# Softmax attention of a hybrid layer: two heads of a row block in one place, alternating between halves of the partitions, three units' last values deferred

## The chip, the cores and the metric

The kernel runs on one core of a Trainium2 chip, as one launch. The metric is the device time of that core in microseconds (us). TensorE does the matmuls (rows named PE) and loads their weights (PEld), VectorE is DVE, ScalarE is ACT, GpSimd is POOL; SP only issues transfers.

## What is computed

One layer of a streaming encoder: 512 tokens of a new stream (prompt) and 64 tokens of a running one (sample), width 2048. After a norm, one input projection feeds four mixers; their outputs are joined, projected back and added, and a SwiGLU block follows. The mixer that the change touches is the softmax attention with forget gates ("fox"), 8 heads of 64:

```python
h = _rms(x, pr['ln1'])
(..., c_q, c_k, c_v, c_f, c_g, ...) = _split_in(h @ pr['w_in'])
...
fq = _rms(fs(c_q), pr['fox_q_norm']) * (FOX_HEAD_DIM ** -0.5)
fk = _rms(fs(c_k), pr['fox_k_norm'])
K = jnp.concatenate([fox_k, fk], axis=1);  V = jnp.concatenate([fox_v, fv], axis=1)
cum = jnp.cumsum(jnp.concatenate([fox_lf, flf], axis=1), axis=1)
# per head, keys s <= t:  softmax(q k^T + cum_t - cum_s) @ v
yc = o.reshape(b, T, GROUP_W) * jax.nn.sigmoid(c_g)
```

The prompt's queries go in four row blocks of 128 (block tb sees 128 (tb + 1) keys); the sample's 64 queries see 128 cached keys and 64 new ones.

## The kernel before

Phase 1 is the input projection, in 53 blocks of 128 columns, each in two halves. A half is 48 matmuls (8 tiles of the contraction, three products of high and low parts, two token halves of 288 columns) that accumulate in `pair[0]` or `pair[1]`. Weights stream in by SP, ACT makes their high part `w_hi` three halves ahead (`hi_half`), POOL the low part `w_lo`; after a block ACT moves the sums out (`evacuate`).

The mixers' own work is cut into units and stages, which a list made at build time (`ORDER`) puts between the halves. All engines walk the same list; each engine's queue runs in program order. The attention has four units (n = 0 to 3, two heads each) of nine stages, 0 to 8. While unit n runs, the projection of the next unit's four columns (cq, ck, cv, cg) passes; behind unit 3 the last mixer's columns pass.

- Stage 0: ACT squares q and k; it also stores the previous unit's result (`store_y`, a DMA from ACT's queue) and for that waits on `y_done`, which DVE tells after the unit's last multiplication.
- Stages 1 and 2: TensorE sums the squares (`block_ones`), ACT and DVE make the normed q and k, TensorE transposes k and v.
- Stage 3: the scores of items 0 and 1.
- Stages 4 to 8: ten items per unit, `FOX_ITEMS`: items 0 and 1 are the sample of head 0 and head 1, items 2 to 9 the prompt's row blocks 0 to 3, both heads in turn. Item i uses score bank i % 2 of `pair[2]` and the buffers `fx_ex[i % 2]` and `fx_pt[i % 2]`; head 0 lies on partitions 0 to 63 and head 1 on 64 to 127.

An item goes through six steps: scores on TensorE (a bias product `fx_ch`,`cum_t`, then q k^T over 64 partitions, then the causal mask through `maskneg`), the row maximum on DVE, the exponential with its row sum on ACT, the division on DVE, transposes on TensorE to `pair[3]` (columns 512 and up, one place for all items), a copy to `fx_pt` on ACT, and at last the values on TensorE (`fox_output`), whose result has 64 partitions: the head's half of `pair[3]`. In an fp32 product every matmul stands twice in the trace (two passes).

`fox_item(n, i)` issues on TensorE: values of item i - 1, transposes of item i, scores of item i + 2. A stage s of 4 to 8 has two items (`FOX_STEPS`): the even one stands in the middle of the half ahead of the stage (`middle`, after 4 of its 8 tiles), the odd one behind that half. The last values, of item 9, follow the transposes of item 9 at once. In unit 3 two stages (6 and 8) have no half ahead of them.

Of the kernel before, what the change touches and what calls it, by code (L numbers as in the profile page):

```python
# [12 lines left out]
P = 128  # L13
# [241 lines left out]
def fox_middle(after):  # L255

    if after[:2] == ("stage", "fox") and after[3] in FOX_STEPS:
        return after[2], FOX_STEPS[after[3]][0]
    return None


def hybrid_layer(nc, a, o):
# [4 lines left out]
    with ctx:  # L267
# [494 lines left out]
        def _(pe):  # L762
# [3 lines left out]
            def gemm_half(value, at, h, dst, inputs_of=None, middle=None, tokens=(0, 1)):  # L766
# [5 lines left out]
                for k in range(8):  # L772
                    if k == 4 and middle:
                        fox_item(*middle)
# [158 lines left out]
            def fox_scores(n, i):  # L933
                base = 10 * n
                hh, tb = FOX_ITEMS[i]
                pb = 64 * hh
                if i >= 2:
                    pe.wait_ge(S["fx_expd"], base + i - 1)
                bank = pair[2][:, 512 * (i % 2):512 * (i % 2) + 512]
# [4 lines left out]
                q = fx_q[pb:pb + 64, t_0:t_0 + m_]  # L944
                mm(bank[0:m_, 0:keys], cum_t[0:104, q0:q0 + m_], fx_ch[hh][0:104, k0:k0 + keys], True, False)
                if tb < 4:
                    mm(bank[0:m_, 0:keys], q, fx_k[pb:pb + 64, 0:keys], False, False)
                else:
                    mm(bank[0:m_, 0:PAST], q, fx_kc[pb:pb + 64, :], False, False)
                    mm(bank[0:m_, PAST:keys], q, fx_k[pb:pb + 64, t_0:t_0 + m_], False, False)  # L950
                r = slice(0, P) if m_ == P else slice(pb, pb + NS_TOK)
                mm(bank[0:m_, keys - m_:keys], ident_r[r, r], maskneg[r, r], False, True
                   ).then_inc(S["fx_score"], 1)
# [15 lines left out]
            def fox_output(n, i):  # L969
                base = 10 * n  # L970
                hh, tb = FOX_ITEMS[i]
                pb = 64 * hh
                pe.wait_ge(S["fx_ptd"], base + i + 1)
                pt = fx_pt[i % 2]
                if tb < 4:
                    if i == 2:
                        pe.wait_ge(S["fx_osd"], n + 1)
                    out = pair[3][pb:pb + 64, tb * P:(tb + 1) * P]
                    for b in range(tb + 1):
                        m = mm(out, fx_v[:, b, pb:pb + 64], pt[:, b * P:(b + 1) * P], b == 0, b == tb)  # L980
                else:
                    out = pair[3][pb:pb + 64, 0:NS_TOK]
                    mm(out, cache_v[:, P * n + pb:P * n + pb + 64], pt[:, 0:NS_TOK], True, False)
                    m = mm(out, fx_v[0:NS_TOK, 4, pb:pb + 64], pt[0:NS_TOK, NS_TOK:2 * NS_TOK], False, True)
                m.then_inc(S["fx_pv"], 1)

            def fox_item(n, i):


                if i > 0:  # L990
                    fox_output(n, i - 1)
                fox_transposes(n, i)
                if i + 2 < 10:
                    fox_scores(n, i + 2)

            def fox(n, s, u):
# [11 lines left out]
                elif s == 3:  # L1008
# [3 lines left out]
                    fox_scores(n, 1)  # L1012
                if s in FOX_STEPS:
                    fox_item(n, FOX_STEPS[s][1])
                    if s == 8:
                        fox_output(n, 9)
# [18 lines left out]
            middle = None  # L1035
            for task, after in zip(ORDER, ORDER[1:] + [("end",)]):
                if task[0] == "half":
                    _, n, h = task
                    middle = fox_middle(after)
# [4 lines left out]
                else:  # L1044
                    _, kind, n, s, u = task
                    if kind == "fox" and s in FOX_STEPS and not middle:
                        fox_item(n, FOX_STEPS[s][0])
                    mixers[kind](n, s, u)
                    middle = None
# [123 lines left out]
        def _(act):  # L1173
# [270 lines left out]
            def fox(n, s, u):  # L1444
                if s == 0:
                    unit_starts(u)
                    store_y(u - 1)
                    if n > 0:
# [4 lines left out]
                    squares(fx_sqk, part[u % 2, 1][:, 0:TOK], "fx_sqd")  # L1453
                elif s == 1:
# [63 lines left out]
            for task, after in zip(ORDER, ORDER[1:] + [("end",)]):  # L1518
                if task[0] == "half":
# [7 lines left out]
                    if middle:  # L1527
                        fox_act_item(*middle)
# [926 lines left out]
```

## Time and profile before

| what | value |
|---|---|
| median of 3 runs | 2677.28 us (2675.26 to 2677.34) |
| profiled execution, first to last instruction | 2674.2 us |
| PE busy in it | 2615.7 us |
| DVE, ACT, POOL busy | 1692.8, 1104.1, 361.6 us |
| attention units 1 and 2, from unit to unit | 77 us each |

The three runs' median is 3.1 us above the profiled span. In a row of the trace's order of time stand the start, the length, the engine, the kernel's line, the operation, out<-in, the shape and a count; in brackets the idle time of the engine just before it and what ended it. The tiles `fx_q`, `fx_k`, `fx_ex`, `fx_pt`, `fx_v` are all cut from one buffer, and so have the name `scratch`. A shape `64*128 64x256` is a matmul over 64 partitions with 128 output partitions and 256 columns that stream. A matmul's length has its pipeline in it; where matmuls follow each other, the distance of their starts tells what one costs.

### The profile page before, as it was taken

How to read it: one execution, taken by the hardware profiler on the slowest of the kernel's cores; microseconds unless marked ns; L12 is line 12 of the kernel's file. 1: busy time of each engine (PE TensorE's matmuls, PEld its weight loads, DVE VectorE, ACT ScalarE, POOL GpSimd, SP SyncE). 2: the span in 40 equal slices, each digit the busy share in tenths (PEclk: the TensorE clock that was granted, in tenths of full speed). 3: DMA queues.
4: the chain of work that ended last, by engine and by line, in shares of the span. 5: the costliest groups of instructions: out<-in, count | busy, mean ns of one | idle time of the engine just before them, and what ended most of it. 6: DMA issues, size and time to landing. Idle time of an engine off the chain costs nothing.

```text
span 2674.2 us, 45547 instructions
## 1 busy us (share of the span) xinstructions
PE 2615.7 (98%) x19267; PEld 2556.7 (96%) x19267; DVE 1692.8 (63%) x2318; ACT 1104.1 (41%) x1526; POOL 361.6 (14%) x167
## 2 busy tenths in 40 slices
PE   8999999999999999989999999999999999999998
PEld 8999999998888999989999999999999999999998
DVE  5846444422212753397777777777777766888787
ACT  5334544443334722254443434444444344333334
POOL 3443322222222433300000000000000000000000
PEclk9999999999999999999999999999999999999999
DMA  7323222222223363225454544444444474656543
GB/s 230 99 68 96 74 71 71 71 79 67 62 61 101 98 189 115 75 68 157 126 157 126 153 130 148 135 143 140 141 142 142 133 284 157 224 195 218 174 160 116
DMA packets 418500, 347.42 MB, mean 130 GB/s; under 512 B 15560, under 2 KB 395700, under 8 KB 417724
## 3 DMA queue, kind: packets, MB, share of 16 engines
q1 hardware_dynamic: 400500, 328.83, 40.8%
q10 hardware_dynamic: 17800, 15.69, 1.9%
q8 instruction: 153, 2.51, 0.4%
q14 instruction: 47, 0.39, 0.0%
HBM read 277.90 MB, written 66.60 MB: 129 GB/s over the span
## 4 chain that ended last, share of the span: by engine, by line
PE 53%; DVE 2%; DMA 1%; issue 1%; ACT 0%; SPq 0%; ACTq 0%; DVEq 0%
PE pair L764 52%; DMA f_raw<-in_w_down_dram 1%; DVE xq L1726 1%; DVE f_lo L1718 0%; PE pair L1159 0%; DVE gx_hi L1718 0%; DVE s_buf L1718 0%; DVE gx_lo L1718 0%; DVE gx_th L1718 0%; DVE glu_t L1718 0%; DVE acc L1718 0%; DVE gx_tl L1718 0%; ACT L1177 0%; DVE glu_lo L1718 0%; ACT f_hi L1177 0%
## 5 line engine op out<-in xcount | busy, mean ns | idle before, releaser
L764 PE MATMUL pair<-gx_lo,f_hi 128*128 128x288 f32 x2520 | 542.6, 297 | 6.2 <-DVE pre L1718 5.7
L764 PE MATMUL pair<-gx_hi,f_hi 128*128 128x288 f32 x2424 | 521.9, 296 | 3.0 <-DVE f_lo L1718 2.0
L1177 ACT ACTIVATE f_hi<-f_raw 128x1024 fp32r<-128x1024 f32 (+4 forms) x328 | 292.8, 894 | 527.0 <-PE pair L764 522.8
L764 PE MATMUL pair<-h_hi,w_hi 128*128 128x288 f32 x2208 | 488.6, 301 | 5.9 <-DVE h_lo L1718 3.5
L764 PE MATMUL pair<-h_lo,w_hi 128*128 128x288 f32 x2208 | 478.2, 296 | 0.0
L764 PE MATMUL pair<-h_hi,w_lo 128*128 128x288 f32 x2208 | 478.2, 296 | 0.0
L716 POOL TENSOR_TENSOR w_lo<-raw,w_hi 128x1024 fp32r<-128x1024 f32 x138 | 343.3, 2491 | 759.6 <-ACT w_hi L1177 759.0
L764 PEld LDWEIGHTS pair<-gx_lo,f_hi 128*128 128x128 f32 x2520 | 415.6, 188 | 6.8 <-DVE pre L1718 6.0
L764 PE MATMUL pair<-gx_lo,f_lo 128*128 128x288 f32 x1424 | 419.9, 295 | 0.0
L764 PEld LDWEIGHTS pair<-gx_hi,f_hi 128*128 128x128 f32 x2424 | 399.4, 188 | 3.7 <-DVE f_lo L1718 2.5
L764 PE MATMUL pair<-dx_hi,f_hi 128*128 128x288 f32 x1232 | 367.6, 298 | 10.5 <-DVE f_lo L1718 5.2
L764 PEld LDWEIGHTS pair<-h_hi,w_hi 128*128 128x128 f32 x2208 | 357.0, 189 | 11.3 <-issue 4.3
L764 PE MATMUL pair<-dx_lo,f_hi 128*128 128x288 f32 x1232 | 365.1, 296 | 0.0
L764 PE MATMUL pair<-dx_hi,f_lo 128*128 128x288 f32 x1232 | 364.9, 296 | 0.0
L1718 DVE TENSOR_TENSOR f_lo<-f_raw,f_hi 128x1024 fp32r<-128x1024 f32 (+4 forms) x328 | 331.6, 1012 | 51.5 <-ACT f_hi L1177 51.3
L764 PEld LDWEIGHTS pair<-h_hi,w_lo 128*128 128x128 f32 x2208 | 358.0, 189 | 0.0
L764 PEld LDWEIGHTS pair<-h_lo,w_hi 128*128 128x128 f32 x2208 | 357.7, 189 | 0.1
L1177 ACT ACTIVATE f_hi<-s_buf 128x1024 fp32r<-128x1024 f32 (+4 forms) x243 | 216.8, 892 | 341.1 <-PE pair L764 333.1
L1718 DVE TENSOR_TENSOR f_lo<-s_buf,f_hi 128x1024 fp32r<-128x1024 f32 (+4 forms) x243 | 246.1, 1013 | 131.5 <-ACT f_hi L1177 130.0
L764 PE MATMUL pair<-gx_hi,f_lo 128*128 128x288 f32 x1048 | 308.9, 295 | 0.0
L764 PEld LDWEIGHTS pair<-gx_lo,f_lo 128*128 128x128 f32 x1424 | 269.2, 189 | 0.0
L764 PEld LDWEIGHTS pair<-dx_hi,f_hi 128*128 128x128 f32 x1232 | 233.6, 190 | 12.7 <-DVE acc L1718 5.6
(228 smaller groups left out, 2967.0 us busy)
## 6 DMA issues: line engine op xcount, KB each, us to landing
raw<-in_w_in_dram SPq DMA_DIRECT2D x52, 1024.0 KB, 5.6
f_raw<-in_w_gate_dram SPq DMA_DIRECT2D x44, 1024.0 KB, 5.8
f_raw<-in_w_up_dram SPq DMA_DIRECT2D x44, 1024.0 KB, 9.7
glu_spill<-glu_hi SPq DMA_DIRECT2D x22, 1008.0 KB, 3.8
glu_spill<-glu_lo SPq DMA_DIRECT2D x22, 1008.0 KB, 3.8
dx_hi<-glu_spill SPq DMA_DIRECT2D x22, 1008.0 KB, 6.8
dx_lo<-glu_spill SPq DMA_DIRECT2D x22, 1008.0 KB, 8.9
f_raw<-in_w_down_dram SPq DMA_DIRECT2D x28, 640.0 KB, 6.4
```

Of the source, the lines that this page charges most:

```text
L716: pool.tensor_tensor(lo, src, hi.bitcast(F32), ALU.subtract).then_inc(S["lo_done"], 1)
L764: return nc.tensor.matmul(out, lhsT, rhs, start=start, stop=stop, **kw)
L1177: return nc.scalar.activation(out, in_, f, **kw)
L1718: return V.tensor_tensor(out, x, y, op)
L1726: return V.scalar_tensor_tensor(out=out, in0=x, scalar=s, in1=y, op0=op0, op1=op1)
```

## The change

- TensorE takes both heads of a row block together. `fox_scores(n, j)` does items 2j and 2j + 1: both biases, then q k^T of head 0 (partitions 0 to 63) and head 1 (64 to 127), each into its own bank, then both masks. `fox_outputs(n, j)` does the values of both, key block by key block, head 0 and head 1 in turn, each into its half of the output partitions.
- In the middle of the half ahead of stage s (j = s - 4) now stand, as `fox_between(n, j)`: values of pair j - 1, transposes of item 2j, scores of pair j + 1. Behind the half stand only the transposes of item 2j + 1.
- The values of pair 4 (items 8 and 9) of units 0 to 2 move into the middle of the next half (`left`); in unit 3 they stay behind the transposes of item 9.
- On ACT, stage 0 no longer waits for the previous unit's `y_done` ahead of the squares (unit 0 still does), and `store_y` comes behind the squares.
- DVE's program and the number of instructions are as before.

```diff
-            def fox_scores(n, i):
+            def fox_scores(n, j):
...
-                if i >= 2:
-                    pe.wait_ge(S["fx_expd"], base + i - 1)
+                if j >= 1:
+                    pe.wait_ge(S["fx_expd"], base + 2 * j)
...
+                for hh in range(2):
+                    mm(bank[hh][0:m_, 0:keys], cum_t[0:104, q0:q0 + m_], fx_ch[hh][0:104, k0:k0 + keys], True, False)
+                heads = [slice(64 * hh, 64 * hh + 64) for hh in range(2)]
                 if tb < 4:
-                    mm(bank[0:m_, 0:keys], q, fx_k[pb:pb + 64, 0:keys], False, False)
+                    for hh, r in enumerate(heads):
+                        mm(bank[hh][0:m_, 0:keys], fx_q[r, t_0:t_0 + m_], fx_k[r, 0:keys], False, False)
...
-            def fox_output(n, i):
+            def fox_outputs(n, j):
...
-                pe.wait_ge(S["fx_ptd"], base + i + 1)
+                pe.wait_ge(S["fx_ptd"], base + 2 * j + 2)
...
                     for b in range(tb + 1):
-                        m = mm(out, fx_v[:, b, pb:pb + 64], pt[:, b * P:(b + 1) * P], b == 0, b == tb)
+                        for hh, r in enumerate(heads):
+                            m = mm(pair[3][r, tb * P:(tb + 1) * P], fx_v[:, b, r], fx_pt[hh][:, b * P:(b + 1) * P],
+                                   b == 0, b == tb)
...
-            def fox_item(n, i):
-                if i > 0:
-                    fox_output(n, i - 1)
-                fox_transposes(n, i)
-                if i + 2 < 10:
-                    fox_scores(n, i + 2)
+            def fox_between(n, j):
+                if j > 0:
+                    fox_outputs(n, j - 1)
+                if j < 5:
+                    fox_transposes(n, 2 * j)
+                if j < 4:
+                    fox_scores(n, j + 1)
...
                 if s in FOX_STEPS:
-                    fox_item(n, FOX_STEPS[s][1])
-                    if s == 8:
-                        fox_output(n, 9)
+                    fox_transposes(n, FOX_STEPS[s][1])
+                    if (n, s) == (3, 8):
+                        fox_outputs(n, 4)
...
-                    middle = fox_middle(after)
+                    middle = fox_middle(after) or left
+                    left = None
...
+                    if kind == "fox" and s == 8 and n < 3:
+                        left = (n, 5)
...
             def fox(n, s, u):
                 if s == 0:
-                    unit_starts(u)
-                    store_y(u - 1)
-                    if n > 0:
+                    if n == 0:
+                        unit_starts(u)
+                    else:
                         act.wait_ge(S["fx_kout"], 32 * n)
                         act.wait_ge(S["fx_vout"], 32 * n)
                     act.wait_ge(S["evac_done"], 1 + 12 + 16 + 4 * n + 4)
                     squares(fx_sqq, part[u % 2, 0][:, 0:TOK], "fx_sqd")
                     squares(fx_sqk, part[u % 2, 1][:, 0:TOK], "fx_sqd")
+                    store_y(u - 1)
```

On TensorE, stage 6 of unit 1, items 4 and 5, before (a row is one matmul or a run of like ones, with out partitions x columns; the projection's rows, `h_hi` and `h_lo`, stand between the two items):

```order
L764 MATMUL pair<-scratch 64x128 [waits fx_ptd]
L965 MATMUL pair<-ident,scratch 128x128 [waits fx_ptd,fx_pd]
L965 MATMUL pair<-ident,scratch 128x128
L764 MATMUL pair<-fx_ch,cum_t 128x384 [waits fx_expd]
L764 MATMUL pair<-scratch 128x384
L764 MATMUL pair<-maskneg,ident_r 128x128
L764 MATMUL pair<-h_hi,w_hi 128x288 x2
...
L764 MATMUL pair<-h_hi,w_lo 128x288 x2
L764 MATMUL pair<-scratch 64x128 [waits fx_ptd]
L764 MATMUL pair<-scratch 64x128
L965 MATMUL pair<-ident,scratch 128x128 [waits fx_ptd,fx_pd]
```

The same place now:

```order
L764 MATMUL pair<-scratch 64x128 [waits fx_osd,fx_ptd]
L764 MATMUL pair<-scratch 64x128
L970 MATMUL pair<-ident,scratch 128x128 [waits fx_ptd,fx_pd]
L970 MATMUL pair<-ident,scratch 128x128
L764 MATMUL pair<-fx_ch,cum_t 128x384 [waits fx_expd]
L764 MATMUL pair<-fx_ch,cum_t 128x384
L764 MATMUL pair<-scratch 128x384 x2
L764 MATMUL pair<-maskneg,ident_r 128x128 x2
L764 MATMUL pair<-h_hi,w_hi 128x288 x2
...
L970 MATMUL pair<-ident,scratch 128x128 [waits fx_ptd,fx_pd]
```

The values and scores of both heads now stand in the one place in the middle of the half; behind the half only transposes are left.

On TensorE, the end of unit 1 (stage 8, item 9, behind its half), before:

```order
L764 MATMUL pair<-scratch 64x128 [waits fx_ptd]
L764 MATMUL pair<-scratch 64x128 x3
L965 MATMUL pair<-ident,scratch 128x128 [waits fx_ptd,fx_pd]
L965 MATMUL pair<-ident,scratch 128x128 x3
L764 MATMUL pair<-scratch 64x128 [waits fx_ptd]
L764 MATMUL pair<-scratch 64x128 x3
L764 MATMUL pair<-h_hi,w_hi 128x288 [waits lo_done,evac_done]
```

The same place now, to the first product of the next unit:

```order
L970 MATMUL pair<-ident,scratch 128x128 [waits fx_ptd,fx_pd]
L970 MATMUL pair<-ident,scratch 128x128 x3
L764 MATMUL pair<-h_hi,w_hi 128x288 [waits lo_done,evac_done]
...
L764 MATMUL pair<-scratch 64x128 [waits fx_ptd]
L764 MATMUL pair<-scratch 64x128 x7
...
L764 MATMUL pair<-scratch,block_ones 128x288 [waits fx_sqd,y_done]
```

Half of a half (24 projection matmuls) now stands between the last transposes and the values that wait for their copy, and another 24 between these and `block_ones`, which waits for the unit's result.

On ACT, from stage 8 of unit 0 to stage 1 of unit 1, before:

```order
L1177 ACTIVATE scratch<-pair 128x512 [waits fx_t]
L1293 DMA mixed_spill<-y_out 128x576 [waits y_done]
L1177 ACTIVATE scratch<-part 128x576 [waits evac_done,fx_vout,fx_kout]
L1177 ACTIVATE scratch<-part 128x576
L1177 ACTIVATE w_hi<-raw 128x1024 [waits half_used]
```

And now:

```order
L1190 ACTIVATE scratch<-pair 128x512 [waits fx_t]
L1190 ACTIVATE scratch<-part 128x576 [waits evac_done,fx_vout,fx_kout]
L1190 ACTIVATE scratch<-part 128x576
L1306 DMA mixed_spill<-y_out 128x576 [waits y_done]
L1190 ACTIVATE w_hi<-raw 128x1024 [waits half_used]
```

The store and its wait on `y_done` moved behind the two squares; the next `w_hi` stands behind both, as it did.

## Rows read from the trace of the kernel before

**Rows 1.** The page: busy time of TensorE; its granted clock in 40 slices.

```profile
PE 2615.7 (98%) x19267; PEld 2556.7 (96%) x19267; DVE 1692.8 (63%) x2318; ACT 1104.1 (41%) x1526; POOL 361.6 (14%) x167
PEclk9999999999999999999999999999999999999999
```

**Rows 2.** Busy time by stretch: unit 2, unit 3, then the two next phases.

```profile
core 0: us, PE busy (x) PEld busy (x) DVE busy (x) ACT busy (x) POOL busy (x), PEclk, DMA share, GB/s
720.00:797.00 77.00, 76.31 (x519) 67.08 (x519) 15.62 (x37) 29.95 (x58) 19.37 (x8) 1.00 0.25 67
797.00:868.00 71.00, 68.11 (x449) 58.12 (x447) 19.63 (x45) 29.80 (x67) 15.22 (x6) 1.00 0.31 93
868.00:1150.00 282.00, 276.97 (x2055) 274.85 (x2053) 143.58 (x154) 108.39 (x137) 98.83 (x39) 1.00 0.40 116
1200.00:2150.00 950.00, 948.82 (x7096) 948.82 (x7097) 738.46 (x828) 388.47 (x443) 0.00 (x0) 1.00 0.48 143
```

**Rows 3.** TensorE's matmuls in order of time: item 3 of unit 1.

```profile
684.14 0.42 PE L764 MATMUL pair<-h_hi,w_lo 128*128 128x288 f32 x2
684.50 0.43 PE L764 MATMUL pair<-scratch 128*64 128x128 f32 x2
684.86 0.33 PE L965 MATMUL pair<-ident,scratch 128*128 128x128 f32 x1
684.94 0.36 PE L764 MATMUL pair<-fx_ch,cum_t 104*128 104x256 f32 x1
685.24 0.70 PE L764 MATMUL pair<-scratch 64*128 64x256 f32 x2
685.86 0.33 PE L764 MATMUL pair<-maskneg,ident_r 128*128 128x128 f32 x1
686.03 0.48 PE L764 MATMUL pair<-h_hi,w_hi 128*128 128x288 f32 x2
686.34 0.42 PE L764 MATMUL pair<-h_lo,w_hi 128*128 128x288 f32 x2
```

**Rows 4.** TensorE's weight loads in order of time, same stretch.

```profile
684.50 0.19 PEld L764 LDWEIGHTS pair<-scratch 128*64 128x64 f32 x2 [0.16 <-issue]
684.86 0.14 PEld L965 LDWEIGHTS pair<-ident,scratch 128*128 128x128 f32 x1 [0.17 <-issue]
684.86 0.24 PEld L764 LDWEIGHTS pair<-fx_ch,cum_t 104*128 104x128 f32 x1
685.86 0.19 PEld L764 LDWEIGHTS pair<-maskneg,ident_r 128*128 128x128 f32 x1 [0.33 <-issue]
```

**Rows 5.** All engines in order of time: end of unit 1, item 9.

```profile
716.52 1.09 PE L764 MATMUL pair<-scratch 128*64 128x128 f32 x8
717.54 0.66 PE L965 MATMUL pair<-ident,scratch 128*128 128x128 f32 x4
718.23 0.60 ACT L1177 ACTIVATE scratch<-pair 128x512 f32<-128x512 f32 x1 [0.95 <-PE pair L965]
718.88 1.09 PE L764 MATMUL pair<-scratch 128*64 128x128 f32 x8 [0.69 <-ACT scratch L1177]
```

**Rows 6.** TensorE's matmuls in order of time: sample scores of unit 1.

```profile
665.22 0.54 PE L764 MATMUL pair<-scratch 64*64 64x128 f32 x4
665.69 0.24 PE L764 MATMUL pair<-maskneg,ident_r 64*64 64x64 f32 x1
```

**Rows 7.** TensorE's matmuls in order of time: end of unit 3.

```profile
854.30 1.09 PE L764 MATMUL pair<-scratch 128*64 128x128 f32 x8 [0.69 <-ACT scratch L1177]
856.66 1.09 PE L764 MATMUL pair<-scratch 128*64 128x128 f32 x8 [0.69 <-ACT scratch L1177]
```

**Rows 8.** ACT and TensorE in order of time: start of unit 0.

```profile
569.98 0.33 ACTq L1293 DMA_DIRECT2D mixed_spill<-y_out  x1
570.35 1.25 ACT L1177 ACTIVATE scratch<-part 128x576 f32<-128x576 f32 x2 [2.20 <-DVE y_out L1726]
571.75 2.18 PE L764 MATMUL pair<-scratch,block_ones 128*128 128x288 f32 x8 [1.33 <-ACT scratch L1177]
```

More of the change, by code:

```diff
@@ L257, in fox_middle @@
     if after[:2] == ("stage", "fox") and after[3] in FOX_STEPS:
-        return after[2], FOX_STEPS[after[3]][0]
+        return after[2], after[3] - 4
     return None
@@ L773, in gemm_half @@
                     if k == 4 and middle:
-                        fox_item(*middle)
+                        fox_between(*middle)
                     kt = 8 * h + k
@@ L931, in level @@
                 m.then_inc(S["hg_lvl"], 1)
-            def fox_scores(n, i):
+            def fox_scores(n, j):
                 base = 10 * n
-                hh, tb = FOX_ITEMS[i]
-                pb = 64 * hh
-                if i >= 2:
-                    pe.wait_ge(S["fx_expd"], base + i - 1)
-                bank = pair[2][:, 512 * (i % 2):512 * (i % 2) + 512]
+                tb = FOX_ITEMS[2 * j][1]
+                if j >= 1:
+                    pe.wait_ge(S["fx_expd"], base + 2 * j)
+                bank = [pair[2][:, 512 * hh:512 * hh + 512] for hh in range(2)]
                 if tb < 4:
@@ L967, in fox_transposes @@
                 m.then_inc(S["fx_t"], 1)
-            def fox_output(n, i):
+            def fox_outputs(n, j):
                 base = 10 * n
-                hh, tb = FOX_ITEMS[i]
-                pb = 64 * hh
-                pe.wait_ge(S["fx_ptd"], base + i + 1)
-                pt = fx_pt[i % 2]
+                tb = FOX_ITEMS[2 * j][1]
+                pe.wait_ge(S["fx_ptd"], base + 2 * j + 2)
+                heads = [slice(64 * hh, 64 * hh + 64) for hh in range(2)]
                 if tb < 4:
-                    if i == 2:
+                    if j == 1:
@@ L1032, in _ @@
             mixers = {"small": small, "ssd": ssd, "hgrn": hgrn, "fox": fox, "lru": lru}
-            middle = None
+            middle, left = None, None
             for task, after in zip(ORDER, ORDER[1:] + [("end",)]):
@@ L1046, in _ @@
                     if kind == "fox" and s in FOX_STEPS and not middle:
[L1047 removed]
+                        fox_between(n, s - 4)
                     mixers[kind](n, s, u)
+                    if kind == "fox" and s == 8 and n < 3:
+                        left = (n, 5)
                     middle = None
@@ L1527, in _ @@
                     if middle:
-                        fox_act_item(*middle)
+                        fox_act_item(middle[0], 2 * middle[1])
                     if h == 1:
```

29 lines of the change are left out of this document (16 added, 13 removed).

## The prediction

> **What bounds the kernel now.** First the page: TensorE is busy 2615.7 of 2674.2 us, and its granted clock is at the upper of its two levels, 2.4 GHz, in all 40 slices [rows 1]. Then the stretches: in attention unit 2 it is busy 76.31 of 77 us, with DVE at 15.62, ACT at 29.95 and POOL at 19.37 [rows 2]. So in the changed part TensorE's own queue sets the time. The two phases behind it are full too, 276.97 of 282 and 948.82 of 950 us [rows 2], so a microsecond taken out of the units should reach the end: nothing there waits for a clock of its own.
>
> Then the order of time inside one slot of the attention, item 3 of unit 1 [rows 3]. A projection matmul costs 0.134 us (948.82 / 7096, [rows 2]). From the last projection pair at 684.14 to the second one behind the slot at 686.34 are 2.20 us; two pairs are 0.53, so the slot costs 1.67. A pass of 128 columns of an fp32 product costs 0.107: two passes and eight passes of values reach the next instruction in 0.36 [rows 3] and 1.02 [rows 5], 0.66 for six, and 0.107 is two clock cycles per column. Bias and mask, in a rounded type, I count at one cycle, as the projection's 288 columns in 0.134 nearly are. The slot's own streaming is then 2 value passes 0.21, a transpose 0.11, bias 0.11, four pass lengths of q k^T 0.43, mask 0.05: 0.91. The other 0.76 is **borders**, where the matmul's shape changes: into the values 0.09, values to transposes 0.15, bias to q k^T 0.19, q k^T to mask 0.19, mask to projection 0.16. Between transpose and bias (128 and 104 partitions) there is none. The weight loads show the same: idle 0.16, 0.17, 0.33 just at these places, none at the bias [rows 4].
>
> **The change, part by part.** Borders first. Two single slots pay 2 x 0.78 = 1.56. A pair pays 0.78 once, 0.10 for a second bias and a second mask (each has a weight load that streams no longer cover; estimate 0.05 each, the distance of the two loads of the first row, which span 0.19 where one takes 0.14 [rows 4]) and 0.09 where the lone transposes give way to the projection (as into the values). That is 0.97, a gain of 0.59.
>
> By the same ledger, with the sample's extra borders, the pairs give: items 0 and 1 0.66, items 2 and 3 0.55, items 4 to 7 twice 0.59; the first scores, two heads at one time, 0.40. Sum 2.79 per unit.
>
> The end of a unit: four transposes at 717.54 take 0.41, the copy on ACT runs from 718.23 to 718.83, and the values start at 718.88 [rows 5]. TensorE loses 0.93 there. The deferred values find their copy done a half of 24 projection matmuls (3.2 us) later. They pay their own borders, 0.36, and item 9's slot keeps 0.09, against 0.93 + 0.16 + 0.09 + 0.27; with item 8's slot unchanged at 0.33 the gain is 1.00. Units 0 to 2 thus give 3.79 each, 11.4.
>
> What waits on the deferred values: DVE's last two multiplications, `y_done`, and behind that ACT's store with the next `w_hi` in its queue, and `block_ones`. Values in the middle of the half end about 3.2 us ahead of its end, DVE and the store need about 1.5, the next `w_hi` 1.0; it is made three halves (about 20 us) ahead. Priced at nothing; if that cover were gone, each wait would cost what a transpose's copy costs now, 0.7.
>
> Unit 3 has no half ahead of stages 6 and 8. There the values of a pair follow the transposes they need at once, and the transposes of item 9 must wait for the copy of item 8, since both use one place. Before, two such waits stood at its end [rows 7]; now three do, and one at stage 6 (items 2 and 3). I take the smaller copies as shorter: 0.72, 0.82, 0.85, 0.93 against 0.94 and 0.93. Unit 3 gains 0.40 + 0.66 + 0.66 + 0.16 = 1.9.
>
> Unit 0's squares no longer stand behind a store of 0.33 (569.98 to 570.35); TensorE waits for them 1.33 [rows 8], and gets 0.4 back. Borders and waits together: 11.4 + 1.9 + 0.4 = **13.7 us**.
>
> Then the **halves side by side**. No row of before has two neighbouring passes in different halves, so what they do is bounded. At worst each pass takes its full 0.107 as now: gain 0. At best the second pass of one head runs beside the first of the other, at every change of head. Values alternate over 1, 2, 3, 4 key blocks per pair; of 4 passes per block all but the ends can lie side by side, 1 + 3 + 5 + 7 = 16 passes, 1.71 us. Scores can hide one pass of each pair, (1 + 2 + 3 + 4) x 0.107 = 1.07; the sample 0.32. Sum 3.1 per unit, 12.4 for four. Between the ends: one in every four passes hidden, which a load that has to follow the start of the pass ahead of it would allow (as the loads stand now, one behind each start): 10 x 0.107 for the values, 1.07 for the scores, 0.21 for the sample, 2.35 per unit, **9.4 us**. I take this: passes of 64 partitions or 64 outputs cost the same 0.107 as full ones, so half of the array is idle in them, and three quarters of the best is what loads as they now run would leave.
>
> On this the Trainium skill, page "TensorE: Matmul & The Clock Gate", Part 3, states that matmuls in different row or column groups of the array run at the same time, starts some 4 ns apart; by it the sum would be the upper end, 13.7 + 12.4. No row here shows it.
>
> Sum against the profiled execution: 2674.2 - 13.7 - 9.4 = 2651.1; the median of the runs is 3.1 above the span, so **2654**.
>
> **The rivals.**
>
> 1. Side by side gains nothing: passes stream one behind the other. For it: every pass in the rows does. Then 13.7 alone: 2663.6.
>
> 2. Each change of head shows its weight load. Per unit 22 changes load 64 columns and 4 load 128: at 0.05 and 0.11 (estimate, twice) 1.5 us, 6.2 for four units. Gain 7.5, 2669.8. Against it: loads inside a run of passes show no idle time [rows 4]. The skill's page "TensorE: Matmul & The Clock Gate", Part 3, section "The mechanism", speaks for it: a load overlaps a running matmul only where the row group differs, and the values of both heads share all rows. By that rule only the values and the sample's masks would pay. The rows of one and the same group disagree with the rule as it stands.
>
> 3. Slower: each change of head is a border as those between shapes. The place is `fox_outputs` and the q k^T rows; 88 changes at 0.15 and 16 at 0.19 are 16.2 us against 13.7 gained: 2679.8. It decides from 13.7 / 104 = 0.13 us per change. For it: the sample's q k^T and mask have one printed shape, 64*64, the same partitions, and still a border of 0.15 lies between them (four passes, 0.32 long, start at 665.22, the mask at 665.69 [rows 6]), so equal shapes are no proof of none. Against it: in that place the operands' type changes, and between heads it doesn't.
>
> 4. The change does what it says on TensorE, but a queue starves it: ACT held by the store, or scores that wait for both exponentials (`fx_expd`, base + 2j) and stop the projection behind them. The exponentials of a pair stand behind the copies of the pair before, some 2 us after a half's end, and the scores come 3.2 us or more after it. One lost microsecond per stage (20 of them) would make it 2674. Little speaks for it: DVE and ACT are idle over half the time [rows 2].
>
> **How the numbers follow.** Forecast 0.56 (2648 to 2660, since the gain from overlap may be 3.4 to 12.4 and the ledger of borders is good to some 3), rival 1 0.22, rival 2 0.09, rival 3 0.07, rival 4 0.06. The range of 2648 to 2671 takes in the forecast, rivals 1 and 2; left out are rivals 3 and 4 and a little at the low end, under 0.2. A measurement of this kernel tells a change from none at about 0.2%, 5.4 us. Faster by more: forecast, rivals 1 and 2 and a bit of 4 less what of 2 falls short, 0.86. Within: 0.09, rivals 3 and 4 for the most part. Slower by more: 0.05, from rival 3 with a border of 0.19 or more at each change.
>
> **What would show each step right or wrong.** In the changed profile the middle slot of items 4 and 5 should be one stretch of about 3.2 us without overlap, or 2.8 with one pass in four hidden, and the slot behind the half should cost 0.3. The 16 value passes at a unit's end should span 1.7 us if rival 1 holds, 1.3 by the forecast, 1.0 at best, and 2.8 by rival 3. The idle 0.69 of TensorE ahead of the last values should be gone in units 0 to 2 and stand four times in unit 3, and the 1.33 of unit 0 should be near 0.95. If a unit lasts 77 us less 3.8, the borders alone made the time; less 6.1, the halves run side by side. New waits of TensorE on ACT or DVE in units 0 to 2, or at the next phases' starts, would make the prediction wrong.

## The result and the profile after

The changed kernel takes **2643.88 us** (median of 4 runs, 2641.04 to 2647.07) beside 2676.61 of the kernel before, measured with it: a ratio of 0.9876, 95% interval 0.9864 to 0.9889. It is faster by 32.7 us where 23 were forecast, and the time lies below the range (2648 to 2671).

The page of the profiled execution (span 2639.3 us, 34.9 less than before), the two lines that answer to [rows 1]:

```profile
PE 2579.5 (98%) x19267; PEld 2534.8 (96%) x19267; DVE 1691.2 (64%) x2318; ACT 1101.6 (42%) x1526; POOL 361.9 (14%) x167
PEclk9999999999999999999999999999999999999999
```

The number of matmuls is the same, 19267, and TensorE's busy time is 36 us less. Busy time by stretch, as in [rows 2]: unit 1 and unit 3 (us; then busy time and count of PE, PEld, DVE, ACT, POOL, the clock, DMA):

```profile
639.00:707.00 68.00, 68.00 (x519) 62.59 (x519) 15.24 (x37) 28.98 (x59) 19.25 (x9) 1.00 0.28 76
775.00:831.00 56.00, 50.57 (x381) 44.16 (x381) 18.88 (x43) 25.05 (x58) 14.78 (x6) 1.00 0.32 87
```

A unit with 519 matmuls took 77 us and takes 68, in which TensorE is busy without a break; in unit 3 it is idle for 5.4 of 56 us. The length of a unit can be read from where `block_ones` begins. In TensorE's order of time, first four rows of the kernel before, then four of the changed kernel: the starts of units 1, 2 and 3, and the next mixer's first product (`lru_w`), which ends unit 3.

```profile
649.14 0.41 PE L764 MATMUL pair<-scratch,block_ones 128*128 128x288 f32 x1
726.39 0.41 PE L764 MATMUL pair<-scratch,block_ones 128*128 128x288 f32 x1
803.66 2.10 PE L764 MATMUL pair<-scratch,block_ones 128*128 128x288 f32 x8
864.17 2.12 PE L764 MATMUL pair<-scratch,lru_w 128*128 128x290 f32 x8
```

```profile
638.97 0.41 PE L764 MATMUL pair<-scratch,block_ones 128*128 128x288 f32 x1
707.16 0.41 PE L764 MATMUL pair<-scratch,block_ones 128*128 128x288 f32 x1
775.36 2.10 PE L764 MATMUL pair<-scratch,block_ones 128*128 128x288 f32 x8
830.72 2.12 PE L764 MATMUL pair<-scratch,lru_w 128*128 128x290 f32 x8
```

That is 77.25 before and 68.19 now: 9.06 us per unit, where 6.1 were forecast (3.79 for borders and waits, 2.35 for the halves). The whole 34.9 us of the span divide so: units 0 to 2, 27.25 (231.91 from 571.75 to 803.66, now 204.66 from 570.70 to 775.36); unit 3, from its `block_ones` to the next mixer's first product, 5.15 (60.51, now 55.36); ahead of unit 0, 1.05, of which 0.40 is its squares; behind unit 3, 1.45. The 2.1 us outside of the changed places (0.65 and 1.45) fit TensorE's clock and not the change, though no run takes them apart: the mean granted clock is 0.994 in the profiled execution before and 0.996 in this one, which is the fastest of the four (2641.04; the others have 0.992 to 0.994). Without them 32.8 are left, which is what the medians say (32.7).

Why a unit is so much shorter stands in two places. The middle slot of items 4 and 5, TensorE's order of time, unit 1 (it answers to [rows 3], with both heads in one place):

```profile
675.65 0.43 PE L764 MATMUL pair<-h_hi,w_lo 128*128 128x288 f32 x2
676.01 0.44 PE L764 MATMUL pair<-scratch 128*64 128x128 f32 x4
676.38 0.44 PE L970 MATMUL pair<-ident,scratch 128*128 128x128 f32 x2
676.57 0.59 PE L764 MATMUL pair<-fx_ch,cum_t 104*128 104x384 f32 x2
677.09 0.92 PE L764 MATMUL pair<-scratch 64*128 64x384 f32 x4
677.94 0.44 PE L764 MATMUL pair<-maskneg,ident_r 128*128 128x128 f32 x2
678.22 0.49 PE L764 MATMUL pair<-h_hi,w_hi 128*128 128x288 f32 x2
678.54 0.42 PE L764 MATMUL pair<-h_lo,w_hi 128*128 128x288 f32 x2
```

From 675.65 to 678.54 are 2.89 us; less two projection pairs (0.53) the slot costs 2.36, where 2.8 was forecast and 3.2 without overlap. The four passes of q k^T over 384 columns reach the masks in 0.85 us (677.09 to 677.94). Before, the two passes of one head (item 4) needed the same time, 0.84 us (690.27 to 691.11):

```profile
690.27 0.91 PE L764 MATMUL pair<-scratch 64*128 64x384 f32 x2
691.11 0.33 PE L764 MATMUL pair<-maskneg,ident_r 128*128 128x128 f32 x1
```

So the second head's passes cost nothing. The same with the values, matmuls and then weight loads, at the end of unit 1:

```profile
702.85 1.09 PE L764 MATMUL pair<-scratch 128*64 128x128 f32 x16
703.87 0.53 PE L764 MATMUL pair<-h_hi,w_hi 128*128 128x288 f32 x2
702.85 0.85 PEld L764 LDWEIGHTS pair<-scratch 128*64 128x64 f32 x16 [0.17 <-issue]
```

Sixteen passes reach the next instruction in 1.02 us. In [rows 5] eight did, in 1.02 too. In the records behind this row the passes start in twos: 703.007 and 703.014, 703.116 and 703.123, and so on, one pass of head 0 and one of head 1, 7 ns apart, a new pair each 0.109 us. Their weight loads go in the same twos. The scores' passes do likewise (677.094 and 677.101, then 677.521 and 677.528). By the program's order these are both heads' first passes, then both second ones: it is not the second pass of one head that runs beside the first of the other.

What waits now. Unit 0's squares (it was 1.33 in [rows 8]), then all of TensorE's waits around the two stages of unit 3 that have no half ahead:

```profile
570.70 2.18 PE L764 MATMUL pair<-scratch,block_ones 128*128 128x288 f32 x8 [0.93 <-ACT scratch L1190]
...
805.42 0.44 PE L764 MATMUL pair<-scratch 128*64 128x128 f32 x4 [0.80 <-ACT scratch L1190]
...
807.29 0.62 PE L764 MATMUL pair<-fx_ch,cum_t 104*128 104x384 f32 x2 [1.07 <-ACT scratch L1190]
...
819.66 0.88 PE L764 MATMUL pair<-scratch 128*64 128x128 f32 x12 [0.58 <-ACT scratch L1190]
...
821.90 0.63 PE L970 MATMUL pair<-ident,scratch 128*128 128x128 f32 x4 [0.78 <-ACT scratch L1190]
823.22 1.09 PE L764 MATMUL pair<-scratch 128*64 128x128 f32 x16 [0.69 <-ACT scratch L1190]
```

From unit 0's 0.93 to the end of unit 2 TensorE waits for no other engine. In unit 3, besides a wait of 1.51 at its stage 3 that was there before as well, the four waits for a copy were forecast, the 1.07 of the scores for an exponential was not.

### The profile page after: what moved, and what is told of

Its sections match the earlier page's. It is cut to its first block, busy times and chain, and to the rows that moved or that the text cites. A ratio compares the mean times of both kernels' runs of the same rounds, so it can differ in the third digit from the quotient of the medians.

```text
span 2639.3 us, 45544 instructions
## 1 busy us (share of the span) xinstructions
PE 2579.5 (98%) x19267; PEld 2534.8 (96%) x19267; DVE 1691.2 (64%) x2318; ACT 1101.6 (42%) x1526; POOL 361.9 (14%) x167
## 4 chain that ended last, share of the span: by engine, by line
PE 53%; DVE 2%; DMA 1%; issue 1%; ACT 0%; SPq 0%; ACTq 0%; DVEq 0%
PE pair L764 53%; DMA f_raw<-in_w_down_dram 1%; DVE xq L1740 1%; DVE f_lo L1732 0%; PE pair L1172 0%; DVE gx_hi L1732 0%; DVE s_buf L1732 0%; DVE gx_lo L1732 0%; DVE gx_th L1732 0%; DVE glu_t L1732 0%; DVE acc L1732 0%; DVE gx_tl L1732 0%; ACT L1190 0%; DVE glu_lo L1732 0%; ACT f_hi L1190 0%
```

## The experiments

The table has one row for each kernel: the median, the ratio to the kernel before measured with it (its median was 2676.34 to 2677.05 beside the other kernels), and the length of unit 1 from `block_ones` to `block_ones` in the profiled execution.

| kernel | us | ratio, 95% interval | unit 1, us |
|---|---|---|---|
| before | 2676.61 | | 77.25 |
| changed | 2643.88 | 0.9876 (0.9864 to 0.9889) | 68.19 |
| both heads on one half | 2665.79 | 0.9956 (0.9939 to 0.9973) | 73.17 |
| scores on one half | 2654.35 | 0.9912 (0.9895 to 0.9928) | 70.75 |
| values on one half | 2652.25 | 0.9911 (0.9894 to 0.9927) | 70.63 |
| values head by head | 2649.09 | 0.9891 (0.9875 to 0.9908) | 69.01 |
| values in runs of two blocks | 2644.84 | 0.9886 (0.9870 to 0.9903) | 68.32 |
| no deferral | 2648.00 | 0.9887 (0.9871 to 0.9904) | 69.10 |
| pairs in the state-space mixer too | 2635.54 | 0.9852 (0.9835 to 0.9868) | 68.19 |
| unit 3 rearranged | 2642.19 | 0.9869 (0.9854 to 0.9884) | 68.20 |
| both of these | 2630.35 | 0.9828 (0.9815 to 0.9842) | 68.20 |

### Both heads on one half

The order, the count and the shapes stay; only the halves go (both heads' values are summed into one place, so the result is another). That leaves the borders and the waits.

```diff
-                heads = [slice(64 * hh, 64 * hh + 64) for hh in range(2)]
+                heads = [slice(0, 64) for hh in range(2)]
...
-                            m = mm(pair[3][r, tb * P:(tb + 1) * P], fx_v[:, b, r], fx_pt[hh][:, b * P:(b + 1) * P],
+                            m = mm(pair[3][0:64, tb * P:(tb + 1) * P], fx_v[:, b, r], fx_pt[hh][:, b * P:(b + 1) * P],
...
```

> The changed kernel, but both heads' q k^T read partitions 0 to 63 and both heads' values write output partitions 0 to 63 (head 1's results are wrong, the shapes, places and waits are the same). Theory (the two halves of the array work at the same time and this is worth about 20 us, the fewer borders and waits the other 13): about 2664 us, 12 to 13 below before; the 16 last value passes of a unit go from a slot of 1.22 us to about 2.07, the middle slot of items 4 and 5 from 2.36 to about 3.2. Rival (the gain is the place alone: fewer borders, covered waits): within 5 us of the changed kernel's 2644, slots as there.

Measured: 2665.79 us. The last values of unit 1, TensorE and its loads:

```profile
714.23 1.96 PE L764 MATMUL pair<-scratch 128*64 128x128 f32 x16
716.12 0.53 PE L764 MATMUL pair<-h_hi,w_hi 128*128 128x288 f32 x2
714.22 1.72 PEld L764 LDWEIGHTS pair<-scratch 128*64 128x64 f32 x16 [0.16 <-issue]
```

Sixteen passes of the same shape take 1.89 us here and 1.02 on two halves, and their loads 1.72 instead of 0.85. The slot of items 4 and 5 costs 3.20. So the pairing and the deferral alone gave 11.1 us by the medians (the kernel before had 2676.89 beside it) and 4.1 per unit, and the halves 21.9 us by the medians (2665.79 to 2643.88) and 5.0 per unit. 2663.6 was worked out for rival 1, a change without overlap, and this kernel is that, 2.2 us above it. That the sums agree so well is in part luck: units 0 to 2 gave about 1 us more than the ledger of borders had, while unit 3 shows no gain: it took 63.2 us in the profiled execution, 60.5 before, some 7 us of it at the lower clock.

### Scores on one half, values on one half

The two edits of the kernel with both on one half, each alone. First the scores (in `fox_scores`):

```diff
-                heads = [slice(64 * hh, 64 * hh + 64) for hh in range(2)]
+                heads = [slice(0, 64) for hh in range(2)]
```

Then the values (in `fox_outputs`, the sample's lines likewise):

```diff
-                            m = mm(pair[3][r, tb * P:(tb + 1) * P], fx_v[:, b, r], fx_pt[hh][:, b * P:(b + 1) * P],
-                                   b == 0, b == tb)
+                            m = mm(pair[3][0:64, tb * P:(tb + 1) * P], fx_v[:, b, r], fx_pt[hh][:, b * P:(b + 1) * P],
+                                   b == 0 and hh == 0, b == tb and hh == 1)
```

> The changed kernel, but both heads' q k^T read partitions 0 to 63 (head 1's scores are wrong); the values alternate between the output halves. Theory: the scores' overlap goes, 2.13 us for the prompt and 0.32 for the sample per unit, 9.8 in all: about 2654; the values' slot at a unit's end stays 1.22. Rival (only output halves or only partition halves overlap): no change, 2644, or the full loss of the kernel with one half for both.

> The changed kernel with the values of both heads summed into one half of the output partitions (so the attention's result is the sum of both heads), the scores still on alternating halves: the counterpart of the run with scores on one half, which lost 10.5 us. Theory (scores and values gain by the halves each for itself, 22 us together): 2655, the 16 last passes 2.08 and items 4 and 5 about 2.57. Rival (they share a cause, such as less total load on the weight path): less than 8 us lost, under 2652.

Measured: 2654.35 and 2652.25. In unit 1 the scores lose 2.56 us of overlap and the values 2.44; together 5.00, and with both on one half 4.98 are lost. So the two kinds gain each for itself: scores, where the halves are of the contraction's partitions, and values, where they are of the output's partitions. The last values took 2.08 with values on one half and 1.22 with scores on one half, as expected. So did items 4 and 5 with values on one half (2.57). In the median the values cost 8.4, less than the 11 expected, between the rival's bound (8) and the theory. The profiled executions of this kernel and of the changed one, which both kept the upper clock in unit 3, say 9.5: 7.3 in units 0 to 2 and 2.2 in unit 3 (57.55 us beside 55.36). So the theory's size is about right and the rival's is not.

### Values head by head, and in runs of two blocks

How near must two passes stand to run together? First all key blocks of head 0 and then all of head 1; then two blocks of each in turn.

```diff
-                    for b in range(tb + 1):
-                        for hh, r in enumerate(heads):
+                    for hh, r in enumerate(heads):
+                        for b in range(tb + 1):
```

```diff
-                    for b in range(tb + 1):
+                    for b0 in range(0, tb + 1, 2):
                         for hh, r in enumerate(heads):
-                            m = mm(pair[3][r, tb * P:(tb + 1) * P], fx_v[:, b, r], fx_pt[hh][:, b * P:(b + 1) * P],
-                                   b == 0, b == tb)
+                            for b in range(b0, min(b0 + 2, tb + 1)):
+                                m = mm(pair[3][r, tb * P:(tb + 1) * P], fx_v[:, b, r], fx_pt[hh][:, b * P:(b + 1) * P],
+                                       b == 0, b == tb)
```

> The changed kernel, but in a pair the values of head 0 go over all key blocks first, then those of head 1. Theory A (only products that stand next to each other in the queue overlap): per unit 1.28 us of the values' 2.13 are lost, 5.1 in all: about 2649; the last value slot about 1.22 + 0.64 = 1.86. Theory B (TensorE takes work for the free half from further back in its queue): no change, 2644, slot 1.22.

> The changed kernel with the values in runs of two key blocks per head (four passes of head 0, four of head 1, and so on). With all blocks of a head in one run the 16 last passes of a unit cost 1.70, and head 1 began when head 0 still had four passes to go. Theory 1 (TensorE starts a pass out of turn when no more than about four passes of the other half are ahead of it): runs of four passes lie fully side by side, the 16 passes cost 1.22 to 1.35 as in the changed kernel, time 2644. Theory 2 (only neighbours in the queue run side by side): three passes of 16 are hidden, 13 x 0.109 + 0.36 = 1.78, and the time is about 2649.

Measured: 2649.09 and 2644.84. The last values of unit 1, head by head, then (second fence) in runs of two blocks:

```profile
706.37 1.58 PE L764 MATMUL pair<-scratch 128*64 128x128 f32 x16
707.88 0.53 PE L764 MATMUL pair<-h_hi,w_hi 128*128 128x288 f32 x2
```

```profile
703.60 1.14 PE L764 MATMUL pair<-scratch 128*64 128x128 f32 x16
704.67 0.53 PE L764 MATMUL pair<-h_hi,w_hi 128*128 128x288 f32 x2
```

Sixteen passes in runs of eight reach the projection in 1.51 us, in runs of four in 1.07, alternating by one product (runs of two) in 1.02, on one half in 1.89. In the records of the first, head 0's passes start from 706.372 on, each 0.109 us, and head 1's first at 706.866, beside head 0's fifth: with three more of head 0 still queued ahead of it. (The signal that the program sends with head 0's eighth and last pass stands on the eleventh start, at 707.187, so three of head 1 did start ahead of it.) From there on both go side by side, until head 1's last four go alone. So neither expectation of the first run was right in its mechanism: more passes are hidden than neighbours alone would hide (1.86) and fewer than all (1.22), the slot costs 1.70. Its median is the 2649 of theory A, but that is in part chance: a unit is 0.82 us longer, where A said 1.28, and in its profiled execution the clock fell in unit 3 (57.69 us beside 55.36). The second run's theory 1 holds: four passes ahead cost 0.05 us at most (slot 1.27, theory 2 said 1.78). The slot whose values are two blocks per head did not lose in the first run either (3.02 beside 3.01).

### No deferral

```diff
-                    if (n, s) == (3, 8):
+                    if s == 8:
                         fox_outputs(n, 4)
...
-                    if kind == "fox" and s == 8 and n < 3:
-                        left = (n, 5)
```

> The changed kernel, but the last values of every unit follow the transposes of item 9 at once, as in unit 3. Theory: TensorE waits about 0.7 us for the copy again at the end of units 0 to 2 (three idle times of 0.69), 0.9 to 1.0 us per unit: about 2647. Rival (the deferral moves the wait elsewhere, to the store or the block_ones behind it): no change, 2644, and an idle time at block_ones that the changed kernel has goes.

Measured: 2648.00, and the unit's end so:

```profile
700.84 0.60 PE L970 MATMUL pair<-ident,scratch 128*128 128x128 f32 x4
702.23 1.09 PE L764 MATMUL pair<-scratch 128*64 128x128 f32 x16 [0.79 <-ACT scratch L1188]
703.25 0.53 PE L764 MATMUL pair<-h_hi,w_hi 128*128 128x288 f32 x2
```

The wait is back, 0.79, and a unit is 0.91 longer (69.10 beside 68.19), forecast 1.00. By the medians the deferral is worth some 4 us, but the intervals of the two ratios overlap, so the 2.7 us of three units are what is shown.

### The same pairs in the state-space mixer

If halves side by side are what gained, another place with 64 output partitions should gain alike. The state-space mixer has four heads per unit, eight in all, whose products go one after the other into the halves of `pair[3]`. Here two heads go in turn; the second head's decayed masks (`sd_att`) get the place that `sd_cd` had, and the exponentials that stood there are made in place in `sd_row`.

```diff
-                if 4 <= s <= 8:
-                    hh = s - 5
...
-                        for c, (t_0, n) in enumerate(CHUNKS):
-                            out = pair[3][pb:pb + 64, t_0:t_0 + n]
-                            m = mm(out, sd_v[0:n, c, vc], sd_att[0:n, t_0:t_0 + n], True, c == 0)
-                            if c > 0:
-                                m = mm(out, sd_s[:, c - 1 if c < 4 else 4, vc], sd_cd[:, t_0:t_0 + n], False, True)
+                if s in (6, 8):
...
+                    for c, (t_0, n) in enumerate(CHUNKS):
+                        for hh, r, vc in heads:
+                            m = mm(pair[3][r, t_0:t_0 + n], sd_v[0:n, c, vc], sd_atts[hh % 2][0:n, t_0:t_0 + n],
+                                   True, c == 0)
+                        if c > 0:
+                            for hh, r, vc in heads:
+                                m = mm(pair[3][r, t_0:t_0 + n], sd_s[:, c - 1 if c < 4 else 4, vc],
+                                       sd_row[hh][:, t_0:t_0 + n], False, True)
```

> The changed kernel with the same treatment for the state-space mixer: its four heads of a unit go in pairs (heads 0 and 1 at stage 6, 2 and 3 at stage 8), the products of the two heads in turn, each into its half of the output partitions; the second head's masks lie in a second buffer. In the changed kernel each of the eight heads costs TensorE 2.38 us, of which 1.71 are passes, and there are waits of 0.2 and 0.7 at the third head of each unit. Theory (passes into different output halves run side by side, both passes of both heads): a pair costs 2.1 to 2.4 instead of 4.75 to 5.4, 2.4 to 2.7 less for each of four pairs, about 10 us in all: 2634, if DVE and ACT, which now have a head's exponentials one behind the other, are still ready half a stage earlier. Rival (the gain in the attention came from the borders that the pairing took away): only one set of borders per pair goes, 0.67, 2.7 us in all: 2641.

Measured: 2635.54. One head in the changed kernel, then (second fence) two heads here:

```profile
156.05 2.26 PE L764 MATMUL pair<-scratch 128*64 128x128 f32 x18
158.23 0.52 PE L764 MATMUL pair<-h_hi,w_hi 128*128 128x288 f32 x2
```

```profile
163.01 0.66 PE L765 MATMUL pair<-scratch 128*64 128x128 f32 x8
...
164.96 0.34 PE L765 MATMUL pair<-sd_row,scratch 128*64 128x64 f32 x4
165.22 0.53 PE L765 MATMUL pair<-h_hi,w_hi 128*128 128x288 f32 x2
```

One head took 2.18 us from its first pass to the projection, two heads take 2.21: the second is free. About four times 2.4 us and the waits of 0.2 and 0.7 are saved; unit 0 of the attention begins 9.7 us earlier (`block_ones` at 561.05 instead of 570.70). That is near the theory's 10 us and excludes the rival's 2.7. By the medians alone it would be less clear, since the intervals of this ratio and the changed kernel's overlap a little. The span is only 7.3 shorter, and the next study says where the rest went.

### Unit 3 and the clock

From `block_ones` of unit 3 to the next mixer's first product are 55.36 us in the changed kernel (775.36 to 830.72) and 58.45 with the state-space pairs (765.70 to 824.15), though the program is the same there. Busy time by stretches of 2 us of that run, from the waits on (the clock is the figure behind POOL's):

```profile
796.00:798.00 2.00, 0.93 (x7) 0.56 (x4) 0.34 (x2) 1.85 (x4) 0.00 (x0) 0.92 0.00 0
798.00:800.00 2.00, 2.00 (x6) 0.63 (x5) 0.18 (x1) 0.00 (x0) 0.00 (x0) 0.50 0.00 0
...
802.00:804.00 2.00, 2.00 (x11) 2.00 (x10) 1.19 (x5) 1.12 (x4) 0.00 (x0) 0.50 0.00 0
804.00:806.00 2.00, 2.00 (x15) 1.84 (x16) 0.40 (x1) 0.69 (x1) 1.23 (x1) 0.87 0.00 0
```

The changed kernel at the same two waits:

```profile
806.00:808.00 2.00, 0.93 (x6) 0.46 (x6) 0.52 (x2) 1.51 (x4) 0.00 (x0) 1.00 0.00 0
808.00:810.00 2.00, 2.00 (x14) 1.46 (x15) 0.56 (x1) 0.36 (x1) 0.00 (x0) 1.00 0.00 0
```

Behind the waits of 0.80 and 1.07 the granted clock went from its upper level, 2.4 GHz, to the lower, 1.2, for some 7 us, which cost 3.1 us; in the other profile, with the same waits, it stayed up. It fell at this place in the profiled executions of five of the variants (one half, scores on one half, head by head, no deferral, state-space pairs) and not in three (changed, values on one half, runs of two blocks); before the change, TensorE was busy without a break there, and it did not fall. In two of the five (one half, no deferral) the clock had also fallen earlier in unit 3, behind the single wait of 1.51 that every one of these kernels has. Where the 1.07 comes from, ACT's order of time in the changed kernel shows:

```profile
804.55 0.65 ACT L1190 ACTIVATE part<-pair 128x576 f32<-128x576 f32 x1 [1.02 <-PE pair L764]
805.09 0.27 ACT L1190 ACTIVATE scratch<-pair 128x128 f32<-128x128 f32 x1
805.38 1.28 ACT L1190 ACT_TABLE_LOAD   x1
806.68 0.47 ACT L1190 ACTIVATE scratch<-pair,cols 128x256 f32<-128x256 f32 x1
```

ACT moves a block of the projection out first, which waits for the half's end, then makes item 3's copy, then loads a table, then makes item 5's exponential, for which the scores of items 6 and 7 wait at 807.29. Rearranged: the odd item's transposes stand one tile ahead of the half's end, and ACT does its copy and the next exponential ahead of the block.

```diff
-                    if k == 4 and middle:
+                    early = middle in ((3, 1), (3, 3))
+                    if k == (3 if early else 4) and middle:
                         fox_between(*middle)
+                    if k == 7 and early:
+                        fox_transposes(3, 2 * middle[1] + 1)
...
                         fox_act_item(middle[0], 2 * middle[1])
+                    if middle in ((3, 1), (3, 3)):
+                        fox_act_item(3, 2 * middle[1] + 1)
                     if h == 1:
                         evacuate(n)
```

> The changed kernel, with unit 3 alone rearranged where a stage without a half follows (stages 5 and 7): values, transposes and scores in the middle stand one tile of the projection earlier, the odd item's transposes one tile ahead of the half's end instead of behind it, and ACT makes that item's copy and the next exponential ahead of the block's evacuation. In the changed kernel TensorE waits there 0.80 (values for the copy of item 3), 1.07 (scores for the exponential of item 5) and 0.58 (values for the copy of item 7), and in the profiled runs of four of its variants the granted clock fell to 0.50 behind the first two. Theory (these waits come from where the transposes and the exponential stand in the queues, and the clock falls because of them): the three waits are gone or under 0.2, 2.4 us; the clock stays at 1.00 through unit 3; median 2639 to 2641, and the runs lie closer together than 2641 to 2647. Rival (the pipeline of scores, maximum, exponential and division is itself too long for stages without a half): the waits move to the next transposes, under 1 us gained, 2643 to 2645.

> The same rearrangement of unit 3 on top of the pairs of heads in the state-space mixer, whose run had 2635.5 and in its profile a clock of 0.50 for 6 us behind the two waits. Theory: 2.4 us of waits and some 3 us of half clock less, 2630 to 2632. Rival: the waits move, 2634 to 2636.

Measured: 2642.19 (2640.72 to 2643.16) for the changed kernel with this edit, and 2630.35 (2629.86 to 2631.61) with the state-space pairs as well. The end of unit 3 with the edit alone, and (second fence) the stretch with the first two waits in the kernel with both edits:

```profile
819.73 0.88 PE L764 MATMUL pair<-scratch 128*64 128x128 f32 x12
...
821.97 0.63 PE L973 MATMUL pair<-ident,scratch 128*128 128x128 f32 x4 [0.78 <-ACT scratch L1194]
```

```profile
790.00:800.00 10.00, 9.94 (x71) 8.22 (x69) 3.15 (x10) 5.73 (x12) 0.28 (x1) 1.00 0.00 1
```

The 0.58 is gone, of the 0.80 and 1.07 together 0.06 is left, and the clock stays up in unit 3 in both. Unit 3 takes 52.84 us with the edit alone and 52.90 with both (765.64 to 818.54), 5.55 less than with the state-space pairs alone, 2.5 less than in the changed kernel; the three waits are 2.4 of it. The waits did not move; the theory on the waits holds. That they were the cause of the falls is made likely and not shown: with the waits the clock fell in five profiled executions of eight, without them in none of three (before, and these two). On the median the theory holds for both edits together (expected 2630 to 2632). The edit alone gained 1.7 us against an expected 3 to 5, and its ratio can't be told from the changed kernel's. Its profiled execution was at the lower clock around 104 and 134 us, where the changed kernel's was not, and reached unit 0 2.6 us later (573.30 beside 570.70). Its four runs lie within 2.4 us where the changed kernel's lie within 6. The clock goes with that spread: over the whole run its granted share was 0.996 in the changed kernel's fastest run and 0.992 in its slowest. Whether it was unit 3's clock is open, since only profiled executions show the clock by stretch.

The kernel with both edits beats the kernel before and the changed one: 0.9828 (0.9815 to 0.9842) against 0.9876 (0.9864 to 0.9889).

## Why the prediction was right and wrong

- **What bounds it** was right: TensorE stays at 98%, and what the units lost reached the end (33.45 us up to the end of unit 3, 34.9 in the span). One reading was too strong: a 9 in [rows 1] is 90% or more, and the mean granted clock before was 0.994, not 1. The lower level stood ahead of unit 0 and behind unit 3, where the 2.1 us outside of the change's places lie.
- **Borders and waits** were right in units 0 to 2, and not in unit 3 (below, at rival 4). The one-half kernel shows them apart: 4.1 per unit, forecast 3.79; deferral 0.91 of it, forecast 1.00, which leaves 3.2 for the borders, forecast 2.79; unit 0's squares 0.40, forecast 0.4. The cover named for the deferred values held: in unit 1 the store went out at 704.87, the next `w_hi` began at 705.26, and `block_ones` followed at 707.16 without a wait.
- **Halves side by side** is the step that failed, and its upper bound more than its value. "At best the second pass of one head runs beside the first of the other" took over from the present rows that passes start in the queue's order, and let only neighbours meet. That gave 3.1 per unit as the best and 2.35 as taken. Measured were 5.0: both passes of both heads run in twos, so half of all passes is hidden. By that the terms are: values 20 passes of 40, 2.14 (taken 1.07, best 1.71); scores two passes of four in every pair, 2.14 (taken 1.07, which was also the best); the sample twice its best, 0.64. Sum 4.92 per unit, 19.7 for four, beside 9.4 taken and 12.4 as the most. The scores' term was the worse one: it was taken at its supposed best and was half of what there was. The idle half of the array was in the text as a reason; it was not followed to its end, which is that two half passes cost one.
- Of that the Trainium skill, page "TensorE: Matmul & The Clock Gate", Part 3, says that matmuls in different row or column groups run at the same time, starts some 4 ns apart. The trace agrees, with 7 ns. The upper end that the prediction worked out beside that sentence was not that rule's: by it a pair of passes costs about one, an estimate that gives the sum of 4.92 per unit above.
- **Rival 1** (no gain from halves) falls by 1.02 us for 16 passes; its sum is the one-half kernel's time within 2.2 us. **Rival 2** falls by the same row: 16 loads in 0.85, none with idle time between. The same page of the Trainium skill, Part 3, section "The mechanism" (a load overlaps a running matmul only where the row group differs), is not borne out by the values, whose heads share all rows: on two output halves the loads go in twos, on one half they do not (1.72). **Rival 3** falls: no change of head has a border.
- **Rival 4** was put down as 20 waits of a microsecond. In units 0 to 2 there is none; in unit 3 there is one of its kind, the 1.07 for the exponential. The step "one at stage 6" counted the copy and not ACT's queue: an evacuation and a table load ahead of the exponential. Unit 3 gained 5.15 in all; if the halves are worth 5.0 there as elsewhere, borders and waits gave 0.15 of the 1.9 forecast. The 1.07 is most of what is missing; for the other 0.7 no run shows the cause.
- The four waits for copies came to 0.80, 0.58, 0.78 and 0.69 of idle time; the text expected the 0.69 four times, and had 0.72 to 0.93 for each with the borders around it.

In one sum, against the span: units 0 to 2 gave 12.2 from borders and 15.0 from halves, unit 3 0.2 and 5.0, the squares 0.4; 2.1 lie outside of the change's places (0.65 ahead, 1.45 behind), with the clock. The forecast had 11.4, 7.1, 1.9, 2.3 and 0.4.

## What to carry to other kernels

An fp32 product that uses 64 of the partitions, of its contraction or of its outputs, left room here for a second one on the other 64: issue the two in turn, a few passes apart at most (here a run of four cost next to nothing, a run of eight 0.5 us), and look in the trace whether the second costs nothing. When an estimate is bounded from rows that show no case of the thing, let the best end be what the idle part of the engine could do in full, not what the present order of the rows suggests. And after work is pulled together, look at the one place in the program where the work that covered the waits is missing: short waits in a row may there cost a fall of the clock on top of themselves.

## What the runs showed that was not expected

- Two fp32 products on different halves run pass by pass together: starts 7 ns apart, whether the halves are of the outputs (values, a pair each 0.109 us for 128 columns) or of the contraction (scores, two pairs of 384 columns in 0.85 us, where one head's two passes took 0.84).
- TensorE takes passes of the other half out of the queue's order: with eight passes of one head ahead, the other head's first starts beside the fifth; with four ahead almost nothing is lost (1.07 us instead of 1.02).
- Weight loads of 64 columns go in twos as well when the output halves differ (16 in 0.85 us), and one by one when they don't (1.72).
- Two waits of 0.80 and 0.86 to 1.07 us, close together, were followed by half clock in five profiled executions of eight, for some 3 us in two of them and some 7 in three; in the one shown the 7 cost 3.1, behind 1.9 us of waits. A single wait of 1.51 was followed by half clock in two of eleven.
